# One decoder layer with 32 routed experts: results added in DRAM to one sum per token, experts paired n with n+16

**Profile.** How to read it: one execution, slowest core, us unless ns; L and a number is a source line. 1 busy time by engine, 2 the same in 40 slices (tenths; PEclk the granted TensorE clock), 3 DMA queues, 4 the chain that set the end, 5 groups by cost and what they waited for, 6 DMA issues and landing times.

```text
span 848.6 us, 11847 instructions
## 1 busy us (share of the span) xinstructions
PE 794.6 (94%) x4924; PEld 615.0 (72%) x4924; DVE 294.2 (35%) x500; ACT 258.2 (30%) x449; POOL 77.5 (9%) x124
## 2 busy tenths in 40 slices
PE   4999999999999999999999999999999988897884
PEld 3999888999998899999999998875433333332231
DVE  6323255665264451211365544144000000000045
ACT  6216344554401143421322221221423222222112
POOL 2000001000203210000000000112111111110002
PEclk9999999999999999999999999989999999999997
DMA  8421231112416343222224339677999999999973
GB/s 246 111 97 52 99 99 50 51 50 68 156 51 215 132 149 100 73 79 99 69 81 161 100 99 423 248 287 284 374 420 420 420 419 420 416 406 412 401 287 128
DMA packets 69255, 175.09 MB, mean 206 GB/s; under 512 B 12531, under 2 KB 41715, under 8 KB 58902
## 3 DMA queue, kind: packets, MB, share of 16 engines
q1 hardware_dynamic: 62214, 156.18, 49.7%
q0 software_dynamic: 6992, 18.21, 5.9%
HBM read 163.86 MB, written 17.90 MB: 214 GB/s over the span
## 4 chain that ended last, share of the span: by engine, by line
PE 78%; DMA 11%; SPq 6%; DVE 2%; issue 1%; ACT 1%; POOL 0%; POOLq 0%; ACTq 0%; DVEq 0%
PE ps L1735 53%; PE ps L2082 8%; PE ps L2100 4%; DMA wgu<-w_up 4%; DMA wd<-w_down 2%; SPq L425 2%; DMA y<-moe_results 2%; SPq L431 2%; SPq L440 2%; PE ps L1855 1%; PE ps L2075 1%; PE ps L2003 1%; DMA xg<-moe_rows,slots 1%; PE ps L1914 1%; DMA moe_results<-yb,slotd 1%
## 5 line engine op out<-in xcount | busy, mean ns | idle before, releaser
L1735 PE MATMUL ps<-xh,wh 128*128 128x288 f32 x832 | 186.0, 299 | 1.3 <-ACT vlo L894 1.1
L1735 PE MATMUL ps<-xh,wl 128*128 128x288 f32 x832 | 183.7, 296 | 0.0
L1735 PE MATMUL ps<-xl,wh 128*128 128x288 f32 x832 | 183.5, 296 | 0.0
L1135 DVE TENSOR_TENSOR wl<-raw,wh 128x2048 fp32r<-128x2048 f32 x36 | 83.0, 2305 | 178.8 <-ACT wh L787 178.5
L1735 PEld LDWEIGHTS ps<-xh,wh 128*128 128x128 f32 x832 | 136.3, 189 | 5.1 <-issue 4.2
L1735 PEld LDWEIGHTS ps<-xh,wl 128*128 128x128 f32 x832 | 136.3, 189 | 0.0
L1735 PEld LDWEIGHTS ps<-xl,wh 128*128 128x128 f32 x832 | 136.2, 189 | 0.0
L2082 PE MATMUL ps<-wgu,gx 128*64 128x512 f32 x512 | 120.4, 623 | 13.4 <-DMA wgu<-w_up 13.0
L2082 PEld LDWEIGHTS ps<-wgu,gx 128*64 128x64 f32 x512 | 40.2, 143 | 90.2 <-issue 89.6
L787 ACT CAST wh<-raw 128x2048 fp32r<-128x2048 f32 x36 | 68.7, 1907 | 56.1 <-PE ps L1735 30.8
L1630 DVE SCALAR_TENSOR_TENSOR hm<-ps,xg,si 128x256 f32<-128x256 f32 x16 | 7.7, 483 | 197.8 <-ACT si L1057 197.8
(11 more groups left out here) (335 smaller groups left out, 926.5 us busy)
## 6 DMA issues: line engine op xcount, KB each, us to landing
wd<-w_down SPq DMA_DIRECT2D x32, 1024.0 KB, 20.1
raw<-w_in SPq DMA_DIRECT2D x26, 1024.0 KB, 5.3
wgu<-w_gate SPq DMA_DIRECT2D x22, 1024.0 KB, 18.5
wgu<-w_up SPq DMA_DIRECT2D x22, 1024.0 KB, 22.2
wgu<-w_gate SPq DMA_DIRECT2D x20, 512.0 KB, 11.6
wgu<-w_up SPq DMA_DIRECT2D x20, 512.0 KB, 19.5
raw<-w_gla_out SPq DMA_DIRECT2D x4, 1024.0 KB, 5.3
raw<-w_o SPq DMA_DIRECT2D x4, 1024.0 KB, 5.1
```

Of the source, the lines that this page charges most:

```text
L1135: tt(wl[par][:, :], raw[par][:, :], wh[par][:, :].bitcast(F32), ALU.subtract).then_inc(lo_ready, 1)
L1735: last.append(mm(out, left(a, k), right(b, k, o), start=k == 0 and n == 0, stop=k == k_tiles - 1 and n == 2))
```

**Timings so far.**

- time, median of 3 runs: 848.37 us (847.91 to 849.83)
- the profiled execution's own time: 850.45 us
- span of its profile: 848.6 us
- PE busy: 794.6 us (94%)
- DVE, ACT, POOL busy: 294.2, 258.2, 77.5 us
- moved by DMA: 175.09 MB, mean 206 GB/s
- DMA share, 591 to 796 us: 1.01, at 409 GB/s
- DMA share, 796 to 848 us: 0.67, at 246 GB/s

**Computes.**

```python
g_top, g_idx = lax.top_k(g_prob, 1)                     # one group of a token
e_top, e_idx = lax.top_k(jax.nn.softmax(e_sel, axis=-1), TOP_K)
weights = g_top * (e_top / jnp.sum(e_top, axis=-1, keepdims=True))
expert_id = g_idx * EXPERTS_PER_GROUP + e_idx
...
hg = jax.nn.silu(jnp.einsum('td,edh->teh', xt, w_gate[sl])) * jnp.einsum('td,edh->teh', xt, w_up[sl])
y = y + jnp.einsum('teh,ehd->td', hg * combine[:, sl, None], w_down[sl])
...
m, c_new, s_new = mixer(rmsnorm(h, norm_mix[l]), ...)
h = h + m
h = h + hmoe(rmsnorm(h, norm_ffn[l]), ...)
return rmsnorm(h, norm_final), ...
```

**Patch.** The experts of a block are now n and n+16, of two groups, so that no token has two rows in one block. ScalarE weights every block's result as it copies it out, and the scatter adds the rows in DRAM to one sum per token, which starts as h, stored a second time for this. Each scatter waits until the one before has landed. At the end one row per token is read back in place of three, and the adding on VectorE and TensorE that went with the other two falls away, as does a scatter of zeros. The slots of a block's second expert fill from the far end; their table on TensorE waits for both stores of h. In the first block half of the input is scaled on VectorE and the gate and up matmuls start on the other half; the weights of the slots need a larger table behind it, and the seventh slot's down weight is loaded after that table. At the opening TensorE starts on three tiles of x and the high part of the first weight, pass by pass, and transposes the other two tiles between the passes.

```diff
-    res_d = nc.dram_tensor("moe_results", (2 * T, D), F32).ap()
+    sum_d = nc.dram_tensor("moe_sums", (T, D), F32).ap()
...
+        def expert(n):
+
+            return n // 2 + NP * (n % 2)
+
+        def rows_of(w, n):
+
+            return w[0, expert(n)].rearrange("(p b) c -> p (b c)", b=RB)
...
+                if i == 2:
+                    load(0, win[:, :, C_Q:C_Q + 256])
...
-            sp.wait_ge(rows_out, 16 * NT)
+            sp.wait_ge(rows_out, 32 * NT)
             load_gate_up(sp, 6)
-            load_down(sp, 6)
...
+                if i == 0:
+                    sp.wait_ge(tabx_full, 2)
+                    load_down(sp, 6)
...
-            def load_rows(i):
-
-                n = ND if i == NPT else P
-                sp.dma_start(hf[0:n, i, :], rows_d[i * P:i * P + n, 0:D]).then_inc(y2_in[i], 16)
-
...
-                sp.dma_start(y2[i][0:n, :, :], res_d[2 * i * P:2 * (i * P + n), :].rearrange(
-                    "(p k) d -> p k d", k=2)).then_inc(y2_in[i], 16)
+                sp.dma_start(y2[i][0:n, 0, :], sum_d[i * P:i * P + n, :]).then_inc(x_in[i], 16)
...
+                pool.dma_start(sum_d[i * P:i * P + n, :], h[0:n, i, 0:D]).then_inc(rows_out, 16)
...
+                if i:
+                    pool.wait_ge(y_out[(i - 1) % 2], 16 * ((i + 1) // 2))
                 pool.indirect_dma_start(
-                    out=res_d, out_offset=bass.IndirectOffsetOnAxis(ap=slotd[:, i:i + 1].bitcast(U32), axis=0),
-                    in_=yb[i % 2][:, :], in_offset=None, bounds_check=2 * T - 1, oob_is_err=False).then_inc(y_out[i % 2], 16)
+                    out=sum_d, out_offset=bass.IndirectOffsetOnAxis(ap=slots[:, i:i + 1].bitcast(U32), axis=0),
+                    in_=yb[i % 2][:, :], in_offset=None, bounds_check=T - 1, oob_is_err=False,
+                    compute_op=ALU.add).then_inc(y_out[i % 2], 16)
...
-            pool.wait_ge(xinfo_ready, 1)
-            c(pool.memset(yb[1][:, :], 0.0))
-            c.sync()
-            pool.indirect_dma_start(
-                out=res_d, out_offset=bass.IndirectOffsetOnAxis(ap=slotd[:, NP - 1:NP].bitcast(U32), axis=0),
-                in_=yb[1][:, :], in_offset=None, bounds_check=2 * T - 1, oob_is_err=False).then_inc(z_out, 16)
...
+            for i in range(3):
+                squares(i)
+            high_of_x(0)
+            high(0, 0)
+            high_of_x(1)
+            high_of_x(2)
+            squares(3)
+            squares(4)
+            high_of_x(3)
...
+            def first_block_half():
+
+                act.wait_ge(x0_full, 1)
+                for k in range(KD // 2):
+                    ins = act.activation(gx[0][:, k, :], ps[:, TB, k * P:(k + 1) * P], ACT.Copy, scale=nf4[:, k:k + 1])
+                    if k == KD // 2 - 1:
+                        ins.then_inc(x0_ready, 1)
+                    else:
+                        c(ins)
...
-                if i == 1:
-                    act.wait_ge(z_out, 16)
+                    act.wait_ge(ws_ready, 1)
                 if i >= 2:
                     act.wait_ge(y_out[i % 2], 16 * (i // 2))
-                if i == NP - 1:
-                    act.wait_ge(ws_ready, 1)
-                act.activation(yb[i % 2][:, :].rearrange("p (a c) -> p a c", a=2), ps[:, 2:4, :], ACT.Copy,
-                               scale=wslot[:, 0:1] if i == NP - 1 else 1.0).then_inc(yb_ready, 1)
-
-            block_t(0)
+                weighted(yb[i % 2], wslot[:, i:i + 1], yb_ready)
...
+            for i in range(3):
+                normed_x(i)
+            low_of_x(0)
             low(0, 0)
-            low_of_x(NT - 2)
-            low_of_x(NT - 1)
+            low_of_x(1)
+            low_of_x(2)
+            normed_x(3)
+            normed_x(4)
...
-            slot_hot("pk", hot_s).then_inc(hot_ready, 1)
+            dve.wait_ge(rows_out, 32 * NT)
+            for k in range(2):
+                for n, (dst, order) in enumerate(((hot_s, iob), (hot_s2, iobr))):
+                    ins = tt(dst[:, k, :, :], order[:, :].rearrange("p (a s) -> p a s", a=1).to_broadcast((P, NT, B)),
+                             wide(r["pk"][:, k, :], B), ALU.is_equal)
+                    if n:
+                        ins.then_inc(hot_ready, 1)
+                    else:
+                        c(ins)
...
+            c(tt(hot_xw[:, :, :, :].rearrange("p k j s -> p (k j) s"),
+                 iox[:, :].rearrange("p (a s) -> p a s", a=1).to_broadcast((P, 2 * NT, XB)),
+                 r["bk"][:, :, :].rearrange("p k (j a) -> p (k j) a", a=1).to_broadcast((P, 2 * NT, XB)),
+                 ALU.is_equal))
             for k in range(2):
-                ins = tt(hot_w[:, k, :, :], hot_e[:, k, :, NE - 2:NE], wide(wts[:, k, :], 2), ALU.mult)
-                if k:
-                    ins.then_inc(hotx_ready, 1)
-                else:
-                    c(ins)
+                c(tt(hot_w[:, k, :, :], hot_e[:, k, :, :], wide(wts[:, k, :], NE), ALU.mult))
+            c.sync()
...
+            dve.wait_ge(xgt_full, 1)
+            for k in range(KD // 2, KD):
+                ins = ts(gx[0][:, k, :], ps[:, TB + 1, (k - KD // 2) * P:(k - KD // 2 + 1) * P], nf4[:, k:k + 1], None,
+                         ALU.mult)
...
-            def add_rows(i):
-
-                n = ND if i == NPT else P
-                dve.wait_ge(y2_in[i], 32)
-                hv = hf[0:n, i, :]
-                c(stt(hv, y2[i][0:n, 0, :], wts[0:n, 0, i:i + 1], hv, ALU.mult, ALU.add))
-                if i < 2:
-                    c.sync()
-                    c(stt(hv, y2[i][0:n, 1, :], wts[0:n, 1, i:i + 1], hv, ALU.mult, ALU.add))
-
             def add_last_pair(i):
 
                 n, b = ND if i == NPT else P, 2 * (i % 4)
                 dve.wait_ge(lp_full, i + 2)
-                c.sync()
-                hv = hf[0:n, i, :].rearrange("p (a c) -> p a c", a=2)
+                dve.wait_ge(x_in[i], 32)
+                hv = y2[i][0:n, 0, :].rearrange("p (a c) -> p a c", a=2)
                 tt(hv, hv, ps[0:n, b:b + 2, :], ALU.add).then_inc(hf_ready, 1)
...
-            pe.wait_ge(lo_ready, 1)
             w0 = (tiles(wh[0], KD), tiles(wl[0], KD))
             for o in range(2):
-                pe.wait_ge(xt_free, NT if o else 3)
-                for u in range(2):
-                    free(u, N_QK // 2)
-                    ins = three([pair[u][:, o, 0:HALF]], KD, lambda a, k: w0[a][:, k, u * P:(u + 1) * P],
-                                lambda b, k, _: X[b][:, k, o * HALF:(o + 1) * HALF])
-                    if o:
-                        ins.then_inc(w_used if u else unit_full, 1)
+                for n, (a, b) in enumerate(((0, 0), (1, 0), (0, 1))):
+                    if n == 0:
+                        pe.wait_ge(hi_ready, 1)
+                        pe.wait_ge(xh_ready, NT if o else 3)
+                    elif n == 1:
+                        pe.wait_ge(lo_ready, 1)
+                    else:
+                        pe.wait_ge(xt_free, NT if o else 3)
+                    for u in range(2):
+                        if n == 0:
+                            free(u, N_QK // 2)
+                        for k in range(KD):
+                            ins = mm(pair[u][:, o, 0:HALF], w0[a][:, k, u * P:(u + 1) * P],
+                                     X[b][:, k, o * HALF:(o + 1) * HALF], start=n == 0 and k == 0,
+                                     stop=n == 2 and k == KD - 1)
+                        if o and n == 2:
+                            ins.then_inc(w_used if u else unit_full, 1)
+                    if o == 0 and n:
+                        normed_t(n + 2)
...
+                if i == 0:
+                    routing_of_extra_blocks()
+                    pe.wait_ge(gx_ready, 1)
...
-            table(UB + 1, hot_w, 1, col=2 * P).then_inc(tabx_full, 1)
+            table(UB + 1, hot_xw, XP, (hot_r, hot_r), 2 * P + NP, order="p (c h) -> p h c")
+            table(UB + 1, hot_w, NP, col=2 * P).then_inc(tabx_full, 1)
...
-                             start=True, stop=t < 2)
-                if t >= 2:
-                    pe.wait_ge(y2_in[t], 32)
-                    for o in range(2):
-                        ins = mm(ps[0:n, b + o, :], diag[t - 2][0:n, 0:n], y2[t][0:n, 1, o * 512:(o + 1) * 512],
-                                 start=False, stop=True)
+                             start=True, stop=True)
```

More of the change, by code:

```diff
@@ L171, in build @@
         wts = sb("wts", [P, 2, NT])
-        wslot = sb("wslot", [P, 1])
+        wslot = sb("wslot", [P, NPC])
+        slot_half = [sb(f"slot_half{i}", [P, XP], I32) for i in range(2)]
+        cur_half = [sb(f"cur_half{i}", [P, 1], I32) for i in range(2)]
+        curw = sb("curw", [P, 1])
         tok = sb("tok", [P, 1])
@@ L275, in build @@
         iox = sb("iox", [P, XB])
+        iobr = sb("iobr", [P, B])
         iop = sb("iop", [P, 1])
@@ L283, in build @@
         rt = {}
+        hot_xw_at = place[0]
```

(186 more changed lines are left out.)

**Estimate beforehand.** The prediction took the DMA engines to set the expert stage's pace (share 1.01 at 409 GB/s). It summed 848.4 - 1.5 (opening) + 5 (expert stage) - 10 (end) to about 842 us, between 832 and 851.

**After the run.** Change in run time: +0.85%.

The changed kernel takes 856.24 us (855.44 to 858.73, 4 runs) beside 849.10 us for the kernel before on the same chip (847.91 to 850.16, 4 runs): a ratio of 1.0085, 95% interval 1.0064 to 1.0106. It is 7.1 us slower. The profiled execution took 855.44 us, with a span of 853.7 us, 5.1 us more than the span before; that is less than 7.1 us because the profiled execution before, 850.45 us, was longer than the median of its kernel, and this one shorter.

The account below looks back on a forecast made before the run.

Parts of the forecast that it names:

- if each also reads its old sum, that is up to 10 us at that rate, and I take 4: Expert stage: adding scatters cover about 1008 rows, 4.1 MB; reading old sums costs up to 10 us at 409 GB/s, 4 taken.
- the forecast had 5: Expert stage, 591 to 796 us: net 5 us more, from late down weight and adds, less about 1.5 us given back.
- the same sum: Whole kernel: 848.4 - 1.5 (opening) + 5 (expert stage) - 10 (end), so about 842 us.
- each scatter's wait for the one before could stretch the blocks: Expert blocks: adding scatter exceeds 12.6 us; 1.5 us over in each of 13 blocks gives about 861 us; slower overall 0.14.
- The late down weight: Expert stage: the seventh down weight, 1.05 MB, moves into this stage and adds 2.5 us.
- The opening: First mixer product starts near 17 us, not 20.90; 16 transposes move inside, so about 1.5 of 4 us gained remain.
- the split first block: Expert stage: together with the dropped scatter of zeros it gives back about 1.5 us.
- The end: After the last block: one row per token read back instead of three; the last norm comes about 10 us earlier than 843.65.

**Why the prediction was wrong.**

The change was forecast to be faster, 842 us between 832 and 851, and is slower: 856.2 us beside 849.1. The main cause of the measured outcome is the adding scatter. A 4 KB row that a scatter adds to its old content in DRAM holds a DMA engine for 327 ns, a row that it only writes 159 ns (medians of the packet records), and from 591 to 796 us no DMA engine is free (share 1.01). With the adds turned into plain writes and all else of the change kept, so that the sums lack h and one expert's share, the kernel took 838.9 us, 10.7 us faster than before; with the adds alone put into the kernel before it took 865.0 us, 15.4 us slower. The two comparisons put the adds at 17.8 us (10.7 and the 7.1 by which the whole change was slower) and at 15.4 us.

Point by point:

- The failed step is a term of the sum that was mis-sized: "if each also reads its old sum, that is up to 10 us at that rate, and I take 4". The bound came from extra bytes at the stage's rate, and then less than half of it was taken, with no row that spoke for an overlap. Measured from the first block's result to the last, the stage grew from 214.7 to 230.6 us, 15.9 us where the forecast had 5, and 214.4 us remain once the adds are plain writes. So the adds cost 16.2 us there; with these in place of the 4, the same sum gives 854 us.
- The bound itself was too low. It counted about 1008 rows, and the traces have 1094. At 168 ns more each, on 16 engines, these are 11.5 us; by the page's queue shares the adds took 12 us of engine time for the same bytes. The packet records divide the 16.2 us: 12.1 us are on the queue of the gathers and scatters, 1.6 us on that of the weights, whose packets took longer beside the adds, and in 2.5 us more the engines were not busy. Of these last, 1.7 are seen in the last block of the changed kernel, where the down matmuls took 5.35 us in place of 3.65: the mean granted clock was 0.81 (824 to 833 us; part of it at 1.2 GHz in place of 2.4), after PE had been busy for only 4.82 of the 8 us from 819 to 827. In the kernel before with adds alone the three parts are 11.7, 1.6 and 3.1 us, and its last down matmuls kept 3.65 us; so what leaves the engines idle for longer stays open.
- The sentence that each scatter's wait for the one before could stretch the blocks named a slower outcome for another reason. A scatter landed 10.1 us after its issue (median), less than the 12.6 us of a block, and GpSimd waited for the results of the blocks, not for a scatter. The plain scatters have the same waits and lose nothing, and the kernel before with adds has none of them and loses as much. That an adding scatter took 1.59 us of GpSimd to issue, in place of 1.01, is not the cost either: GpSimd sat idle for 101.0 us ahead of these 15 issues.
- The late down weight, put at 2.5 us, cost 0 to 2.5 us when it alone was moved in the kernel before (ratio 1.0013, 0.9998 to 1.0029). Loading it early in the changed kernel was not tried: a table of the slots stands in its place in SBUF until then.
- The opening was to give 1.5 us. That does not follow from its own terms: the product was to start 3.9 us earlier, and the 16 transposes moved inside, at 1.94 us per eight, take all of the 3.9. In the traces the product starts at 15.79 us, and at 16.18 and 17.06 us in two others with this opening, and the transposes inside took 1.04 us per eight at a granted clock of 1.00 (21.5 to 22.7 us). The mixer's end came 2.9 us earlier in the pair of traces, but only 1.1 us on average of three traces each, with a spread of about 2 us. So the gain is small and its size is not shown.
- Against that, "the split first block" was to give something back and did not. The tables wait 1.26 us for the second store of h (in the kernel with plain writes they do not), a table of 1.64 us that had run beside ScalarE's scaling now stands between the halves of the first gate and up matmuls, and 3.26 us of tables stand behind it in place of 1.56 us. The first block's result came 0.5 us later than before, so whatever the opening gave was used up.
- The end gained 11.3 us where 10 were forecast: 21.1 us from the last block's result in place of 32.4. This part was read rightly, from the read-back that held the chain and the VectorE work behind it.

The measured parts add up: 0.5 + 15.9 - 11.3 = 5.1 us, the difference of the spans. The Trainium skill, page "DMA: Bandwidth & Descriptors", section "Rules for kernel authors", says that an accumulate reads its destination and writes it later. The doubled time of a row, 327 ns beside 159, agrees with that. The prediction had the read in view and priced it at 4 us; in a stage at a DMA share of 1.01 no row left room to hide the rest.

**What to carry to other kernels.**

Where the DMA engines set the pace, price a transfer by the time it holds an engine, not by its bytes: here an add in DRAM moved the same bytes as a write, by the profile's count, and held the engines twice as long. Work moved from an end where the DMA engines are half idle into a stage where they are full has to save more at the end than it adds, here 11.3 us against 16. When an upper bound is at hand and no row shows an overlap, put the bound into the sum; here that gives 848 us, nearer but still too low, because the bound went by bytes.

**What the runs showed of the hardware.**

A scatter that adds takes twice the engine time per 4 KB row (327 ns against 159) and 1.59 us of GpSimd's issue in place of 1.01. The page of the profile does not show the rows that it reads: read and written bytes are the same with the adds and without (159.14 and 19.73 MB). Only the packets' time tells of them: the share of the engines (7.9% against 6.6% of the span for the same 20.33 MB) and the lower rate at a full share (387 against 409 GB/s).
